# Modulation vectors and modulated input built in two halves of features, with TensorE sharing the summing

## The chip, the cores and the metric

One core of one Trainium2 chip runs the program. The metric is the device time of one execution in microseconds. The kernel is a hand-scheduled program: each engine (TensorE, VectorE, ScalarE, GpSimd, and SyncE for transfers) has its own list of instructions, and semaphores alone order them.

## The reference

One encoder layer over x (512 tokens, 1024 features, float32) with a condition vector c (1024). What matters here is its front:

```
cond = silu(c)
mod  = cond @ w_mod + b_mod            # 6 x 1024: sh_a, sc_a, g_a, sh_f, sc_f, g_f
u    = x * (1.0 + sc_a) + sh_a
proj = u @ w_in                        # fq, fk, fv, fgate, fforget (8 columns), sq, sk, sv
log_f = log_sigmoid(fforget + b_forget)   # cumulative sum biases the forgetting attention
```

After it come two kinds of attention (8 heads each), an output projection, a layer norm, a router, 16 experts of which each token uses 2, and a second layer norm. None of that computation is touched.

## The kernel before

**Tiling.** Features lie on partitions: the 1024 features of the input are 8 contraction tiles t of 128. `uT[:, t, :]` is u transposed (128 features x 512 tokens). The projection has seven groups of 512 columns (FQ, FK, SQ, SK, GATE, FV, SV), each made of 4 units; unit u needs 8 tiles and fills one PSUM bank (u % 4). Each float32 product is three float32r matmuls (`product`, issued at L972): high x high, high x low, low x high. So both operands are split: ScalarE writes the high part, VectorE (or GpSimd) the remainder.

**Streams.** SyncE loads 1 MB pieces into six RAW slots in the order of the list FRONT (`front_stream`). A "mod" piece is two contraction tiles of one 1024-wide segment of w_mod (24 pieces: 6 segments, 4 each). A "win" piece is four contraction tiles of one group of w_in (14 pieces, m = 2g and 2g+1). In FRONT the eight mod pieces of sc_a and sh_a come first, with x (2 MB) behind the third of them, then win 0 and 1; from then on two mod pieces stand ahead of each win piece. A slot is loaded again when `front_freed`, one counter for all pieces, has passed.

**Modulation.** For each mod piece VectorE multiplies two tiles by a per-partition scalar of cond and adds (`mod_piece`, L1340 and L1342, 128x1024 each). After four pieces TensorE multiplies the sum with a column of ones (`mod_column`, L956), which puts the segment's 1024 values into a PSUM column; VectorE adds the bias (L1365) into `modc`.

**Start.** TensorE first waits for `consts`, the last of GpSimd's constants (L524), turns the small vectors (L944), then x in 32 transposes (L949), 28 of them before the two columns of sc_a and sh_a. When both columns are in modc, ScalarE (L705) and VectorE (L1377) apply scale and shift out of PSUM for all eight tiles, ScalarE makes the high parts (L713, two tiles each) and VectorE the low ones (L1358). TensorE starts the projection when `uT_ready` and `uT_ready_d` count all eight tiles. GpSimd makes the low parts of win 0 and 1 (L531), VectorE the other twelve (L1352).

**Order in the projection.** TensorE goes through m = 0 to 13, four units times four tiles each (48 matmuls). After m = 1 come the eight forget columns as float32 matmuls on unsplit uT (L1026). Ahead of m = 3, 5, 7, 9 stands a mod column; ahead of m = 13 a transpose of modc (L995) and the first stick-breaking scores (L983, L986). ScalarE's `unit_out` (L738) and VectorE's `unit_low` (L1417) take units out of PSUM, GpSimd stores them (L539). VectorE computes the forget rows (`forget_rows`, L1394 to L1406) in the middle of this, ahead of win piece 4's low part; their end, `f_ready`, releases SyncE's loads for the first heads (`stream_head`, L386). ScalarE splits win piece m only when TensorE has finished with piece m-4 (`win_high`, L697).

Of the kernel before, what the change touches and what calls it, by code (L numbers as in the profile page):

```python
# [31 lines left out]
P = 128  # L32
D = 1024
T = 512
# [44 lines left out]

def front_stream():  # L80

    order = [("mod", n) for n in range(8)] + [("win", 0), ("win", 1)]
    for n in range(2, WIN_PIECES):
        mods = range(2 * n + 4, min(2 * n + 6, 24))
        order += [("mod", m) for m in mods] + [("win", n)]
    return order

FRONT = front_stream()

MOD_BEFORE = {2 * pos - 1: pos for pos in range(2, 6)}
FRONT_AT = {item: n for n, item in enumerate(FRONT)}

def build(nc, x, c, w_mod, b_mod, w_in, b_forget, out_norm_g, w_out, ln1_g, ln1_b,
# [8 lines left out]
    with ExitStack() as ctx:  # L104
# [82 lines left out]

        def mod_sum(pos):
            return RG[:, pos % 2 * D:(pos % 2 + 1) * D]

        fgt = [RQ[0:HEADS, 6144 + n * T:6144 + (n + 1) * T] for n in range(4)]
# [109 lines left out]
        def mod_bank(pos):  # L301

            return 7 if pos < 2 else 6
# [15 lines left out]
        for name in """rows_landed x_landed wf_landed bf_landed xr_landed br_landed wr_landed  # L319
            lnrow_landed lnrow0_landed consts cols_up cols_ready cond_exp cond_ready mod_summed mod_up mod_ready  # L320
            xT_up uT_ready f_up f_abs f_exp f_ready unit_done unit_ready unit_low gate_ready
# [5 lines left out]
            rconst routed_hot tables_ready idx_now rexp slots_ready prob_e  # L327
            gathered rows_up xT_high xT_ready silu_done h_ready h_up hT_high hT_ready y_out rows_stored
            front_split_h front_freed first_half_used uT_high uT_split_done rows_turned rows_copied mod_stored few_ready x1_ready pair_diag_ready sum_up
            ga_landed u2row_landed gf_landed wout_split wout_free raw_freed split_h split_l piece_used u2_made  # L330
            sp_exp row_set spare_cleared uT_ready_d gather_go u2T_ready_d fin_ask fin_got out_stored dve_step act_step pool_step""".split():
            S[name] = sem(name)
        front_landed = [sem(f"front_landed_{s}") for s in range(RAW_SLOTS)]
# [21 lines left out]

        def load_rows(engine, rows):
# [8 lines left out]
        def _(sp_):  # L365
            load_rows(sp_, ((COL_C, c), (COL_BMOD, b_mod)))

            for n, (kind, m) in enumerate(FRONT):
                if n == 3:
                    sp_.dma_start(x_tok, x_v).then_inc(S["x_landed"], 16)  # L370
                if n >= RAW_SLOTS:
                    sp_.wait_ge(S["front_freed"], n - RAW_SLOTS + 1)
                if kind == "mod":
# [7 lines left out]
                sp_.dma_start(dst, src).then_inc(front_landed[n % RAW_SLOTS], 16)  # L381
# [30 lines left out]
            sp_.wait_ge(S["front_freed"], len(FRONT))  # L412
# [76 lines left out]
        def _(pool):  # L489
            steps = [0]  # L490

            def step(ins):
# [5 lines left out]
            pool.memset(ident[:], 0.0)  # L498
# [5 lines left out]
            pool.memset(one_col[:], 1.0)  # L504
# [3 lines left out]
            pool.affine_select(out=ident[:], in_=ident[:], compare_op=ALU.not_equal, fill=1.0, base=0,  # L508
                               pattern=[[-1, P]], channel_multiplier=1)
# [17 lines left out]
            for m in range(2):  # L527
                n = FRONT_AT["win", m]
                pool.wait_ge(S["front_split_h"], m + 1)
                pool.wait_ge(S["front_freed"], n)  # L530
                pool.tensor_tensor(split_piece(m, 1), raw_piece(n % RAW_SLOTS), as_f32(split_piece(m, 0)),  # L531
                                   ALU.subtract).then_inc(S["front_freed"], 1)
# [14 lines left out]
            pool.wait_ge(S["front_freed"], len(FRONT))  # L547
# [131 lines left out]
        def _(act):  # L679
# [9 lines left out]
            def win_high(m):  # L689

                n = FRONT_AT["win", m]
                act.wait_ge(front_landed[n % RAW_SLOTS], 16 * (n // RAW_SLOTS + 1))
                if m >= SPLIT_SLOTS:
# [4 lines left out]
                               ).then_inc(S["front_split_h"], 1)  # L698

            win_high(0)  # L700

            act.wait_ge(S["mod_ready"], 2)
            def uT_even(t):
                act.wait_ge(S["xT_up"], t + 1)
                act.activation(uT[:, t, :], ps[:, t % 7, :], ACT.Identity,  # L705
                               scale=modc[:, SC_A * KT + t:SC_A * KT + t + 1],
                               bias=modc[:, SH_A * KT + t:SH_A * KT + t + 1]).then_inc(S["uT_ready"], 1)

            def uT_high(t):

                act.wait_ge(S["uT_ready"], t // 2 + 1)
                act.wait_ge(S["uT_ready_d"], t // 2 + 1)
                act.activation(uT_split[0][:, t:t + 2, :], uT[:, t:t + 2, :], ACT.Copy).then_inc(S["uT_high"], 1)  # L713

            for t in (0, 4):
                uT_even(t)
                uT_even(t + 2)
                uT_high(t)
                uT_high(t + 2)
# [9 lines left out]
            def unit_out(u):  # L729
                g, r = divmod(u, 4)  # L730
                if u == 4 * GATE:
                    act.wait_ge(S["mod_up"], 6)
                act.wait_ge(S["unit_done"], u + 1)
                src = ps[:, u % 4, :]
# [19 lines left out]
            for m in range(1, 4):  # L754
                win_high(m)
            for g in range(len(GROUP_COLS)):
                if 2 * g + 4 < WIN_PIECES:
# [1074 lines left out]
```

## Time and profile before

| | us |
|---|---|
| median of 3 runs | 1067.88 (1066.86 to 1069.93) |
| the profiled execution's own time | 1066.51 |
| its span, first to last instruction | 1064.8 |
| TensorE busy | 967.6 (91%) |
| VectorE busy | 849.2 (80%) |
| ScalarE busy | 578.9 (54%) |
| mean granted TensorE clock | 0.962 of 2.4 GHz |

Busy time is the sum of an engine's instructions and is an average over stages of different kinds. Matmuls are pipelined, so the time of a stream of them is read from start to start, not from the duration of one. All times below are microseconds from the start of the span.

### The profile page before, as it was taken

How to read it: one execution, taken by the hardware profiler on the slowest of the kernel's cores; microseconds unless marked ns; L12 is line 12 of the kernel's file. 1: busy time of each engine (PE TensorE's matmuls, PEld its weight loads, DVE VectorE, ACT ScalarE, POOL GpSimd, SP SyncE). 2: the span in 40 equal slices, each digit the busy share in tenths (PEclk: the TensorE clock that was granted, in tenths of full speed). 3: DMA queues.
4: the chain of work that ended last, by engine and by line, in shares of the span. 5: the costliest groups of instructions: out<-in, count | busy, mean ns of one | idle time of the engine just before them, and what ended most of it. 6: DMA issues, size and time to landing. Idle time of an engine off the chain costs nothing.

```text
span 1064.8 us, 12955 instructions
## 1 busy us (share of the span) xinstructions
PE 967.6 (91%) x4512; PEld 782.1 (73%) x4520; DVE 849.2 (80%) x742; ACT 578.9 (54%) x480; POOL 144.1 (14%) x168
## 2 busy tenths in 40 slices
PE   2598999999889992989999999999999999999975
PEld 2467888876666882778888888888888888888752
DVE  4689734468996557789998999999899999899866
ACT  0432222247665131477777777777777777777700
POOL 2310220031222351000000000000000000000012
PEclk9699999999999985899999999999999999999988
DMA  9898953165434424989999999999999999999625
GB/s 346 329 367 315 385 165 104 67 238 159 130 89 161 159 98 136 380 307 366 412 392 392 381 401 383 392 381 379 401 391 392 391 401 391 389 383 399 254 80 197
DMA packets 91260, 316.20 MB, mean 297 GB/s; under 512 B 7392, under 2 KB 7488, under 8 KB 91232
## 3 DMA queue, kind: packets, MB, share of 16 engines
q1 hardware_dynamic: 80144, 280.54, 70.2%
q0 software_dynamic: 7392, 25.80, 6.9%
q10 hardware_dynamic: 3696, 9.48, 2.2%
q8 instruction: 17, 0.28, 0.1%
q14 instruction: 11, 0.09, 0.0%
HBM read 290.08 MB, written 25.72 MB: 297 GB/s over the span
## 4 chain that ended last, share of the span: by engine, by line
PE 75%; DVE 14%; DMA 4%; issue 3%; ACT 2%; POOL 1%; SPq 1%; DVEq 0%; POOLq 0%; ACTq 0%
PE ps L972 67%; PE ps L1250 3%; DVE RG_f L1342 2%; DMA RAW_f<-in_w_mod_dram 2%; DVE RE_f32r L1472 2%; DVE RAW_f L1468 1%; PE ps L1198 1%; DVE RE_f32r L1473 1%; PE ps L986 1%; PE ps L956 1%; DVE nmax L1478 1%; DVE SPLIT_f32r L1352 1%; PE ps L1054 1%; PE ps L1076 1%; DMA RAW_f<-in_w_in_dram 1%
## 5 line engine op out<-in xcount | busy, mean ns | idle before, releaser
L972 PE MATMUL ps<-SPLIT_f32r,RE_f32r 128*128 128x512 f32 x2576 | 613.2, 393 | 8.2 <-DVE RE_f32r L1737 8.2
L972 PEld LDWEIGHTS ps<-SPLIT_f32r,RE_f32r 128*128 128x128 f32 x2576 | 484.2, 189 | 108.5 <-issue 6.0
L1718 DVE TENSOR_TENSOR SPLIT_f32r<-RAW_f,SPLIT_f32r 128x2048 fp32r<-128x2048 f32 x204 | 464.2, 2289 | 50.7 <-ACT SPLIT_f32r L870 47.3
L870 ACT ACTIVATE SPLIT_f32r<-RAW_f 128x2048 fp32r<-128x2048 f32 x204 | 391.3, 1920 | 158.2 <-PE ps L972 157.3
L972 PE MATMUL ps<-RA_f32r,SPLIT_f32r 128*128 128x512 f32 x320 | 103.6, 402 | 7.2 <-DVE RQ_f L1377 3.7
L972 PEld LDWEIGHTS ps<-RA_f32r,SPLIT_f32r 128*128 128x128 f32 x320 | 62.0, 194 | 21.9 <-ACT RQ_f L705 4.0
L638 POOL COPY row_now<-row_idx 128x1 int32 (+1 forms) x17 | 7.8, 461 | 480.9 <-PE ps L1250 480.9
L697 ACT ACTIVATE SPLIT_f32r<-RAW_f 128x2048 fp32r<-128x2048 f32 x14 | 26.6, 1910 | 82.5 <-DMA RAW_f<-in_w_in_dram 53.6
L972 PE MATMUL ps<-RE_f32r,SPLIT_f32r 128*128 128x512 f32 x160 | 63.9, 399 | 0.0
L1342 DVE SCALAR_TENSOR_TENSOR RG_f<-RAW_f,cond,RG_f 128x1024 f32<-128x1024 f32 x42 | 53.9, 1283 | 5.3 <-DMA RAW_f<-in_w_mod_dram 2.9
L1352 DVE TENSOR_TENSOR SPLIT_f32r<-RAW_f,SPLIT_f32r 128x2048 fp32r<-128x2048 f32 x12 | 27.5, 2290 | 27.8 <-ACT SPLIT_f32r L697 26.8
L899 ACT ACTIVATE RE_f32r<-ps 128x1024 fp32r<-128x1024 f32 x35 | 35.5, 1014 | 21.1 <-PE ps L1250 21.1
L1250 PE MATMUL ps<-ident,RA_f 128*128 128x128 f32 x280 | 38.0, 281 | 8.3 <-DMA RA_f<-u_rows,row_now 5.5
L1737 DVE TENSOR_TENSOR RE_f32r<-ps,RE_f32r 128x1024 fp32r<-128x1024 f32 x35 | 42.5, 1215 | 1.4 <-ACT RE_f32r L899 1.4
L1250 PEld LDWEIGHTS ps<-ident,RA_f 128*128 128x128 f32 x280 | 33.9, 144 | 12.9 <-DMA RA_f<-u_rows,row_now 5.6
L972 PE MATMUL ps<-SPLIT_f32r,RA_f32r 128*128 128x512 f32 x128 | 39.4, 389 | 0.0
L623 POOL DMA_INDIRECT RA_f<-u_rows,row_now x18 | 33.3, 1849 | 25.8 <-issue 25.5
L972 PEld LDWEIGHTS ps<-RE_f32r,SPLIT_f32r 128*128 128x128 f32 x160 | 31.1, 194 | 6.5
L570 POOL TENSOR_TENSOR SPLIT_f32r<-RAW_f,SPLIT_f32r 128x1024 fp32r<-128x1024 f32 x8 | 19.9, 2492 | 82.3 <-ACT SPLIT_f32r L817 82.3
L539 POOL DMA_DIRECT2D qk_rows<-RQ_f32r x32 | 19.3, 608 | 83.9 <-DVE RQ_f32r L1417 83.9
L780 ACT ACTIVATE RAW_f<-ps,nmax 128x128 f32<-128x128 f32 (+3 forms) x32 | 15.8, 520 | 22.7 <-DVE nmax L1478 20.7
L972 PEld LDWEIGHTS ps<-SPLIT_f32r,RA_f32r 128*128 128x128 f32 x128 | 24.0, 188 | 5.0
(244 smaller groups left out, 892.8 us busy)
## 6 DMA issues: line engine op xcount, KB each, us to landing
RAW_f<-in_w_gate_dram SPq DMA_DIRECT2D x68, 1024.0 KB, 7.3
RAW_f<-in_w_up_dram SPq DMA_DIRECT2D x68, 1024.0 KB, 7.5
RAW_f<-in_w_down_dram SPq DMA_DIRECT2D x68, 1024.0 KB, 7.1
RAW_f<-in_w_mod_dram SPq DMA_DIRECT2D x24, 1024.0 KB, 9.6
RAW_f<-in_w_in_dram SPq DMA_DIRECT2D x14, 1024.0 KB, 7.8
RQ_f32r<-qk_rows SPq DMA_DIRECT2D x40, 256.0 KB, 4.0
expert_rows<-RA_f ACTq DMA_DIRECT2D x18, 512.0 KB, 6.8
qk_rows<-RQ_f32r POOLq DMA_DIRECT2D x32, 256.0 KB, 5.9
```

The source lines that it names most:

```text
L570: pool.tensor_tensor(split_piece(piece, 1)[:, cs], raw_piece(4 + piece % 2)[:, cs], as_f32(split_piece(piece, 0)[:, cs]), ALU.subtract).th ...
L623: pool.indirect_dma_start(out=rows_in[0:n, :], out_offset=None, in_=u2_dram, in_offset=bass.IndirectOffsetOnAxis(ap=row_now[0:n, :], axis= ...
L697: act.activation(split_piece(m % SPLIT_SLOTS, 0), raw_piece(n % RAW_SLOTS), ACT.Copy).then_inc(S["front_split_h"], 1)
L870: act.activation(split_piece(n0 % SPLIT_SLOTS, 0), raw_piece(n0 % RAW_SLOTS), ACT.Copy).then_inc(S["split_h"], 1)
L899: act.activation(re_part(part), wide_bank(6), ACT.Copy).then_inc(done, 1)
L972: ins = pe.matmul(out, lhs[a], rhs[b], start=first and n == 0, stop=last and n == 2)
L1250: ins = pe.transpose(ps[:, 6 + t // 4, (t % 4) * P:(t % 4 + 1) * P], src[:, t * P:(t + 1) * P], ident[:])
L1342: step(dve.scalar_tensor_tensor(out=acc, in0=home[:, k, :], scalar=cond[:, 0, t:t + 1], in1=acc, op0=ALU.mult, op1=ALU.add))
L1352: dve.tensor_tensor(split_piece(m % SPLIT_SLOTS, 1), raw_piece(n % RAW_SLOTS), as_f32(split_piece(m % SPLIT_SLOTS, 0)), ALU.subtract).then ...
L1472: step(dve.tensor_copy(sp_split_part[n][0], sp_part[n]))
L1718: dve.tensor_tensor(split_piece(n0 % SPLIT_SLOTS, 1), raw_piece(n0 % RAW_SLOTS), as_f32(split_piece(n0 % SPLIT_SLOTS, 0)), ALU.subtract).t ...
L1737: dve.tensor_tensor(re_part(part + 1), wide_bank(6), as_f32(re_part(part)), ALU.subtract).then_inc(done, 1)
```

## The change

The two segments that u needs (sc_a, sh_a) are loaded as eight "early" pieces of 1 MB: four contraction tiles by 512 output features. Pieces 0 to 3 give both segments for features 0 to 511 (input tiles 0 to 3), pieces 4 to 7 for the rest. x comes in two halves of features. Of early pieces 0 to 3 VectorE sums two of the four tiles and TensorE multiplies the other two directly with cond (`early_share`: 8 matmuls with one column each). TensorE turns half of x, takes the first half's columns, and then multiplies tiles 0 to 3 of units 0 to 3 and, in banks 4 to 6, of units 4 to 6, before it takes tiles 4 to 7 of either. x is copied out of PSUM unmodulated; scale and shift are applied tile by tile afterwards, ScalarE writing the high part directly. The forget columns are 16 float32r matmuls on split operands. The late mod pieces follow the win pieces instead of preceding them, and their columns stand ahead of m = 5, 7, 9, 11. forget_rows moves behind the last win piece's low part, with a short `forget_take` in its old place. A slot's reload waits for the counter of its own kind (`mod_used`, `win_low_made`).

```
+MODS_AFTER = {3: 1, 4: 1, 5: 2, 6: 2, 7: 2, 8: 2, 9: 2, 10: 2, 11: 2}
+    order = [("early", 0), ("early", 1), ("win", 0), ("early", 2), ("early", 3), ("win", 2),
+             ("early", 4), ("early", 5), ("win", 1), ("early", 6), ("early", 7)]
+    for m in range(3, WIN_PIECES):
+        order += [("win", m)] + [("mod", n) for n in mods_after(m)]
+X_AT = (2, 5)                    # halves of x ahead of items 2 and 5
+MOD_BEFORE = {5: 2, 7: 3, 9: 4, 11: 5}
+def unit_bank(u):
+    return u % 4 + (4 if u // 4 == 1 else 0)
...
 SyncE, in the loop over FRONT:
+                    if old_kind == "win":
+                        sp_.wait_ge(S["win_low_made"], WIN_ORDER.index(old) + 1)
+                    else:
+                        sp_.wait_ge(S["mod_used"], old + 1)
+                    if old_kind == "early" and old < 4:
+                        sp_.wait_ge(S["early_used"], old + 1)
...
 GpSimd: ident made first, with a semaphore of its own (ident_made); low parts of win 0, 2 and 1
+            for m in WIN_ORDER[0:3]:
...
 ScalarE:
+            def uT_high(t):
+                if t % 4 == 0:
+                    act.wait_ge(S["early_ready"], t // 4 + 1)
+                    act.wait_ge(S["xT_act"], t // 2 + 2)
+                    act.wait_ge(S["xT_dve"], t // 2 + 2)
+                act.activation(uT_split[0][:, t, :], uT[:, t, :], ACT.Identity,
+                               scale=modc[:, SC_A * KT + t:SC_A * KT + t + 1],
+                               bias=modc[:, SH_A * KT + t:SH_A * KT + t + 1]).then_inc(S["uT_high"], 1)
+            xT_out(0); xT_out(2); win_high(0); uT_high(0..3); win_high(2)
+            xT_out(4); xT_out(6); win_high(1); uT_high(4..7); win_high(3)
...
 TensorE:
-            pe.wait_ge(S["consts"], 1)
+            pe.wait_ge(S["ident_made"], 1)
...
+            early_share(0)
+            early_share(1)
+            early_column(0, 0)
+            x_tiles(0)
+            early_share(2)
+            early_share(3)
+            early_column(0, 1)
+            pe.wait_ge(S["consts"], 1)
...
+            wait_piece(0)
+            for t in range(4):
+                pe.wait_ge(S["uT_split_done"], t + 1)
+                for u in range(4):
+                    ins = unit_tile(u, t)
+                if t == 0:
+                    x_tiles(1)
...
+            wait_piece(2)
+            for u in (4, 5, 6):
+                if u == 6:
+                    early_column(1, 0)
+                    early_column(1, 1)
+                for t in range(4):
+                    unit_tile(u, t)
+            wait_piece(1)
+            for t in range(4, KT):
+                pe.wait_ge(S["uT_split_done"], t + 1)
+                for u in range(4):
+                    ins = unit_tile(u, t)
...
+            for t in range(KT):
+                pe.matmul(ps[0:40, 7, :], w_forget_split[:, t, :], uT_split[0][:, t, :], start=(t == 0),
+                          stop=(t == KT - 1), skip_group_check=True)
+            for t in range(KT):
+                ins = pe.matmul(ps[0:HEADS, 7, :], w_forget_split[:, t, 0:HEADS], uT_split[1][:, t, :],
+                                start=False, stop=(t == KT - 1), skip_group_check=True)
...
+            wait_piece(3)
+            for u in (4, 5, 6):
+                for t in range(4, KT):
+                    ins = unit_tile(u, t)
+                ins.then_inc(S["unit_done"], 1)
+            pe.wait_ge(S["f_taken"], 1)
+            for t in range(KT):
+                ins = unit_tile(7, t)
...
+                    if m == 5:
+                        pe.wait_ge(S["unit_ready"], 8)
+                        pe.wait_ge(S["unit_low"], 8)
...
 VectorE:
+                for k in range(4 if half else 2):
+                    t = 4 * part + k
+                    if t == 0:
+                        step(dve.tensor_scalar(acc, home[:, k, :], cond[:, 0, 0:1], None, ALU.mult))
+                    else:
+                        step(dve.scalar_tensor_tensor(out=acc, in0=home[:, k, :], scalar=cond[:, 0, t:t + 1],
+                                                      in1=acc, op0=ALU.mult, op1=ALU.add))
...
+            def uT_low(t):
+                dve.wait_ge(S["uT_high"], t + 1)
+                step(dve.tensor_scalar(uT[:, t, :], uT[:, t, :], modc[:, SC_A * KT + t:SC_A * KT + t + 1],
+                                       modc[:, SH_A * KT + t:SH_A * KT + t + 1], ALU.mult, ALU.add))
+                dve.tensor_tensor(uT_split[1][:, t, :], uT[:, t, :], as_f32(uT_split[0][:, t, :]), ALU.subtract
+                                  ).then_inc(S["uT_split_done"], 1)
...
+            early_piece(0); early_piece(1); xT_out(1); xT_out(3); early_piece(2); early_piece(3); early_modc(0)
+            uT_low(0..3); w_forget_split (memset, copy, subtract)
+            early_piece(4); xT_out(5); xT_out(7); early_piece(5..7); early_modc(1); uT_low(4..7)
...
+            for m in range(3, WIN_PIECES):
+                win_low(m), then the mod pieces of mods_after(m), with the unit_low of finished units;
+                m == 4: unit_low(0..3) and forget_take(); m == 5: unit_low(4..6); m == 6: unit_low(7)
+            forget_rows()
```

## Rows read from the trace of the kernel before

**Rows 1.** The page's chain of work that ended last, shares by engine.

```profile
PE 75%; DVE 14%; DMA 4%; issue 3%; ACT 2%; POOL 1%; SPq 1%; DVEq 0%; POOLq 0%; ACTq 0%
```

**Rows 2.** The chain to 260 us in order of time: start, length, what.

```profile
34.36 3.59 PE ps L956 x16
...
102.64 12.77 PE ps L972 x48
115.42 1.68 PE ps L956 x16
117.09 21.93 PE ps L972 x96
...
208.00 0.11 PE ps L995
...
209.82 10.90 PE ps L972 x48
```

**Rows 3.** TensorE in order of time: start, length, line, what, [idle before <-releaser].

```profile
9.06 0.39 PE L944 MATMUL ps<-ident,col_stage 80*128 80x80 f32 x1 [9.06 <-POOL small L524]
18.69 4.81 PE L949 MATMUL ps<-ident,RQ_f 128*128 128x128 f32 x28 [9.23 <-DMA RQ_f<-in_x_dram]
...
43.85 0.77 PE L972 MATMUL ps<-RA_f32r,SPLIT_f32r 128*128 128x512 f32 x1 [3.66 <-DVE RQ_f L1377]
...
68.29 7.03 PE L1026 MATMUL ps<-RQ_f,w_forget 128*8 128x512 f32 x16
...
102.64 0.47 PE L972 MATMUL ps<-RA_f32r,SPLIT_f32r 128*128 128x512 f32 x1 [3.49 <-DVE RQ_f32r L1417]
```

**Rows 4.** TensorE by stretches: length, busy (x), granted clock, DMA share, GB/s.

```profile
18.00:20.00 2.00, 1.31 (x6) 1.00 1.01 406
...
28.00:30.00 2.00, 0.00 (x0) 0.68 1.02 405
...
46.00:48.00 2.00, 2.00 (x6) 0.50 1.02 410
...
50.00:52.00 2.00, 2.00 (x11) 1.00 0.00 0
```

**Rows 5.** VectorE in order of time, columns as in rows 3.

```profile
10.50 0.17 DVE L1323 TENSOR_TENSOR cond<-cond,cols 128x8 f32<-128x8 f32 x1
...
21.03 2.60 DVE L1342 SCALAR_TENSOR_TENSOR RG_f<-RAW_f,cond,RG_f 128x1024 f32<-128x1024 f32 x2 [2.74 <-DMA RAW_f<-in_w_mod_dram]
...
26.14 8.11 DVE L1342 SCALAR_TENSOR_TENSOR RG_f<-RAW_f,cond,RG_f 128x1024 f32<-128x1024 f32 x6 [0.19 <-DMA RAW_f<-in_w_mod_dram]
...
38.24 2.25 DVE L1377 TENSOR_SCALAR RQ_f<-ps,modc 128x512 f32<-128x512 f32 x3
...
43.89 2.36 DVE L1358 TENSOR_TENSOR RE_f32r<-RQ_f,RA_f32r 128x1024 fp32r<-128x1024 f32 x2
...
51.41 0.75 DVE L1340 TENSOR_SCALAR RG_f<-RAW_f,cond 128x1024 f32<-128x1024 f32 x1 [5.16 <-POOL SPLIT_f32r L531]
...
56.39 2.29 DVE L1352 TENSOR_TENSOR SPLIT_f32r<-RAW_f,SPLIT_f32r 128x2048 fp32r<-128x2048 f32 x1
...
67.98 2.48 DVE L1417 SCALAR_TENSOR_TENSOR RQ_f32r<-ps,RQ_f32r 128x512 fp32r<-128x512 f32 x4 [1.49 <-ACT RQ_f32r L738]
...
75.46 0.74 DVE L1394 TENSOR_SCALAR RQ_f<-ps,bf_col 8x512 f32<-8x512 f32 x1 [0.25 <-PE ps L1026]
...
84.18 0.42 DVE L1406 CAST f_split<-RQ_f 8x512 bf16<-8x512 f32 x1
```

**Rows 6.** ScalarE and GpSimd in order of time, columns as in rows 3.

```profile
33.99 1.91 ACT L697 ACTIVATE SPLIT_f32r<-RAW_f 128x2048 fp32r<-128x2048 f32 x1 [23.96 <-DMA RAW_f<-in_w_in_dram]
...
38.24 1.45 ACT L705 ACTIVATE RQ_f<-ps,modc 128x512 f32<-128x512 f32 x2 [2.35 <-DVE modc L1365]
...
35.98 4.52 POOL L531 TENSOR_TENSOR SPLIT_f32r<-RAW_f,SPLIT_f32r 128x2048 fp32r<-128x2048 f32 x1 [26.98 <-ACT SPLIT_f32r L697]
```

**Rows 7.** SyncE's issues in order of time.

```profile
180.15 0.33 SPq L386 DMA_DIRECT2D RAW_f32r<-qk_rows  x1
```

More of the change, by code:

```diff
@@ L368, in _ @@
             for n, (kind, m) in enumerate(FRONT):
-                if n == 3:
-                    sp_.dma_start(x_tok, x_v).then_inc(S["x_landed"], 16)
+                if n in X_AT:
+                    half = X_AT.index(n)
+                    cs = slice(half * 512, (half + 1) * 512)
+                    sp_.dma_start(x_tok[:, :, cs], x_v[:, :, cs]).then_inc(x_landed[half], 16)
                 if n >= RAW_SLOTS:
-                    sp_.wait_ge(S["front_freed"], n - RAW_SLOTS + 1)
-                if kind == "mod":
+                    old_kind, old = FRONT[n - RAW_SLOTS]
+                    if old_kind == "win":
[4 more added lines that the diff above has]
+                        sp_.wait_ge(S["early_used"], old + 1)
+                if kind == "early":
+                    half, seg, part = early_place(m)
+                    at = EARLY_SEGMENTS[seg] * D + half * 512
+                    src = w_mod_v[:, 4 * part:4 * part + 4, at:at + 512]
+                    dst = tiles(raw_piece(n % RAW_SLOTS), 4)
+                elif kind == "mod":
                     seg, part = MOD_ORDER[m // 4], m % 4
@@ new lines, in x_tiles @@
+            def x_tiles(half):
+                pe.wait_ge(x_landed[half], 16)
+                if half:
+                    pe.wait_ge(S["xT_act"], 2)
+                    pe.wait_ge(S["xT_dve"], 2)
+                for t in range(4 * half, 4 * half + 4):
+                    for b in range(TB):
+                        ins = pe.transpose(ps[:, 4 + t % 4, b * P:(b + 1) * P], x_tok[:, b, t * P:(t + 1) * P],
+                                           ident[:])
+                    ins.then_inc(S["xT_up"], 1)
@@ new lines, in early_share @@
+            def early_share(n):
+                _, seg, part = early_place(n)
+                at = FRONT_AT["early", n]
+                home = tiles(raw_piece(at), 4)
+                pe.wait_ge(raw_landed[at], 16)
+                if n == 0:
+                    pe.wait_ge(S["cond_ready"], 1)
+                for k in (2, 3):
+                    for t in range(4):
+                        col = 4 * seg + t
+                        ins = pe.matmul(ps[:, EARLY_BANK[0], col:col + 1], home[:, k, t * P:(t + 1) * P],
+                                        cond[:, 0, 4 * part + k:4 * part + k + 1], start=(n == 0 and k == 2 and t == 0),
+                                        stop=False, skip_group_check=True)
+                ins.then_inc(S["early_used"], 1)
@@ L952, in mod_column, with early_column @@
+            def early_column(half, seg):
+                pe.wait_ge(S["early_summed"], 2 * half + seg + 1)
+                for t in range(4):
+                    col = 4 * seg + t
+                    ins = pe.matmul(ps[:, EARLY_BANK[half], col:col + 1], early_sum(half, seg)[:, t * P:(t + 1) * P],
+                                    one_col[:], start=(half == 1), stop=True, skip_group_check=True)
+                if seg == 1:
+                    ins.then_inc(S["early_up"], 1)
             def mod_column(pos):
-                pe.wait_ge(S["mod_summed"], pos + 1)
+                pe.wait_ge(S["mod_summed"], pos - 1)
@@ new lines, in _ @@
+            step(dve.tensor_copy(w_forget_split[:, :, 0:HEADS], w_forget[:]))
+            dve.tensor_tensor(w_forget_split[:, :, 32:40], w_forget[:], as_f32(w_forget_split[:, :, 0:HEADS]),
+                              ALU.subtract).then_inc(S["wf_split"], 1)
+            early_piece(4)
+            xT_out(5)
+            xT_out(7)
+            for n in (5, 6, 7):
+                early_piece(n)
+            early_modc(1)
+            dve.wait_ge(S["xT_act"], 4)
+            for t in range(4, KT):
+                uT_low(t)
```

326 lines of the change are left out of this document (173 added, 153 removed).

## The prediction

> **What bounds the kernel now.** I read the chain of work that ended last first. Three quarters of the span are TensorE [rows 1], so the question is where TensorE's first long stream starts and what interrupts it. The chain in order of time answers that [rows 2, 5]: to 34 us the modulation weights arrive and VectorE sums them; then come the mod columns (34.36), the scaling and splitting of x, and from 43.85 us on nearly only matmuls. TensorE's own timeline [rows 3] gives the start of the projection, 43.85, and its interruptions; its end is 220.72 (209.82 + 10.90 [rows 2]). These 177 us can be written as a sum, and the change edits its terms:
>
> - 28 units x 8 tiles x 3 = 672 matmuls. 96 of them take 21.93 [rows 2], 0.2284 each: 153.5.
> - A low clock at the start. The 96 matmuls of m = 0 and 1 take 68.29 - 43.85 = 24.4, not 21.9: 2.5 lost. The granted clock is 0.50 (1.2 GHz) at 46 to 48 and 1.00 (2.4 GHz) at 50; it had fallen at 28 to 30, after TensorE had stood idle [rows 4].
> - The forget columns: 7.03 from 68.29, 7.0 [rows 3].
> - Four mod columns of 1.68: 6.7 [rows 2].
> - The turned modc and first scores, 208.00 to 209.82: 1.8.
> - One stall of 3.5, ended at 102.64 [rows 3], and 12.77 - 10.97 = 1.8 of low clock right behind it [rows 2].
>
> 43.85 + 153.5 + 2.5 + 7.0 + 6.7 + 1.8 + 3.5 + 1.8 = 220.65; the trace says 220.72. What follows the projection (heads, output, experts) starts from its end, and the change leaves that code alone.
>
> **When the first product can start.** Transfers first. Their landings as the engines saw them: x complete (with three mod pieces ahead of it in the queue, the 5th MB) at 18.69 [rows 3]; the 6th MB at 21.03; the 8th at 26.14 [rows 5]; the 11th, win piece 0, at 33.99 [rows 6]. So MB number k lands at about 5.3 + 2.6k. The new order has early 0, early 1, half of x, win 0, early 2, early 3, half of x, win 2, early 4, early 5, win 1, early 6, early 7: early 1 at 10.5, x's first half at 13.1, win 0 at 15.7, early 3 at 21, x's second half at 23.5, win 2 at 26, early 7 at 39. The rows of the new pieces are 2 KB, as w_in's are; the DMA engines ran at 405 to 410 GB/s while both sizes were in flight [rows 4], so I price them alike.
>
> Behind early 3's landing, at 21.0, stands a chain (each priced by its nearest row):
>
> - VectorE: two 128x512 multiply-adds. No such row from SBUF is there; half a 1024-wide one is 1.30 / 2 = 0.65, the 512-wide unit_low is 2.48 / 4 = 0.62 [rows 5], a whole 1024-wide one would be the upper bound, 1.3. I take 0.68 with the hand-over: 22.4. Ahead of it VectorE has only early 0 to 2 (1.3 each) and two copies, done by 20.
> - TensorE: 8 shares with one column each, beside VectorE, then 4 for the column. 16 such took 1.68 at full clock and 3.59 at low [rows 2]: 0.105 or 0.22 each. At full clock 0.4 plus hand-over: 23.0.
> - VectorE's two bias adds, 0.3: 23.3.
> - ScalarE's high part of tile 0: 0.73 was paid for such a tile out of PSUM [rows 6]; I take 0.7: 24.0.
> - VectorE's tile 0: tensor_scalar 0.4 (half of L1340's 0.75 for a 1024-wide one from SBUF, 0.37, is the lower bound; 2.25 / 3 = 0.75 for one out of PSUM the upper [rows 5]) and subtract 2.36 / 4 = 0.6: 25.1.
>
> Win 0 is ready by then: split high at 17 to 19 (1.91), low on GpSimd to 23.5 (4.52) [rows 6]. cond must be there for the shares; now it is there at 10.7 [rows 5] after a turn that waited for GpSimd's constants at 9.06 [rows 3]. That wait shrinks to the identity alone; I count nothing for it, as early 3 is late last. **First product at 25.1, where it was 43.85.** If every link costs its upper bound and the clock is low, it is 28.5; if early 3's sums hide the shares fully and the links are short, 24.
>
> The clock weighs here. The trace shows full clock granted with TensorE at rest until 28 and at 18 to 20 as it began with x [rows 4], so I price shares and transposes at 2.4 GHz. "TensorE: Matmul & The Clock Gate" of the Trainium skill, "What's actually happening", says that the array is at 1.2 GHz when it has been idle and is raised only by sustained work; by that the shares and columns ahead of the first product would cost some 1 to 1.5 us more. The measurement of this case disagrees at the start of the program and agrees at 46 to 48.
>
> **TensorE's list after that, term by term.**
>
> - 672 matmuls: 153.5, unchanged.
> - Low clock at the start: shares and transposes leave TensorE half idle between 10 and 25, so I keep 2.5. Lower bound 0; upper bound 5, if tile by tile work holds it down longer.
> - The second half of x, 16 transposes, now stands inside the stream: 4.81 / 28 = 0.172 each [rows 3], 2.75. They were ahead of the stream before. x's second half landed at 23.5, so no wait.
> - Early columns of half 1: 8 x 0.105 = 0.8.
> - Forget columns: 16 float32r matmuls at 0.2284, 3.65 instead of 7.0. The float32 ones cost 0.44 each; the row that stands nearest to the new kind is the product's.
> - Four mod columns 6.7; turned modc and scores 1.8.
> - The stall before m = 4 (5.3 with its clock loss): gone, below.
> - Small waits at the twelve new hand-overs: 1.5, a judgement between 0 and 6.
>
> 25.1 + 153.5 + 2.5 + 2.75 + 0.8 + 3.65 + 6.7 + 1.8 + 1.5 = 198.3. Against 220.7 that is 22.4 less.
>
> At one column the shares are all weight loading. The same page, "Back-to-back issue gap", gives the isolated gap as N / 2.4 + 2.5 ns, 2.9 ns for one column, and warns that with weight loads the pair sets the pace; by the formula alone 32 shares would cost 0.1 us, by the row's 0.105 us each they cost 3.4, of which only the last 8 can matter here.
>
> **Does anything starve it?** I walked the new lists against each other with the same prices.
>
> - *Win 2* lands at 26; ScalarE has it at 28, GpSimd at 32.6; TensorE wants it after 48 matmuls and the transposes, at 41. *Win 1* lands at 34, low at 41, wanted at 50.
> - *Half 1 of the features.* VectorE waits for the transposes of x's second half (33), then sums early 5 to 7 with 4 tiles each: 2.7 per piece, 42.6. TensorE takes the columns after units 4 and 5, at 46.7. Then ScalarE and VectorE need 1.9 to the first split tile, 49.7; TensorE is busy with unit 6 to 50.4. Each further tile costs VectorE about 1.1 and TensorE 2.7. Covered by 0.7 us; without the cover I pay the difference, 1 to 3 us.
> - *Before unit 7* TensorE waits for forget_take (bank 7). VectorE has before it: low part of win 3 and 4 (2.29 each), mod 8 and 9 (2.6 each), four unit_low (0.62 each): 66.7. TensorE arrives at 73.
> - *Mod columns.* They now need pieces that follow the win piece in the queue: mod 11 before m = 5. VectorE has it at 74, TensorE arrives at 90. The later ones: win piece m waits for TensorE's m-4, so its low part is ready some 5 us after that, two mod pieces 5.3 later, and TensorE is 3 pieces, 33 us, away.
> - *VectorE in all*: per piece 2.3 + 5.3 + 2.5 = 10.1, TensorE 11.0 to 12.6. It keeps up, and starts with a lead of 15 us.
> - *forget_rows late.* It takes 75.46 to 84.60, 9.1 [rows 5]. Now it starts behind win 13's low part, about 4.5 after TensorE's m = 9 (151): ready at 165. SyncE's six loads for the first heads, the stick head's and w_out queue behind it; issuing one takes 0.33 [rows 7]. They were at the stick head's load at 180.15, use at 208 [rows 2, 7]; now issue at about 170, use at 185. That is 15 us less the loads' own 5 or so; behind SyncE's wait stand only these loads.
>
> **The rivals.**
>
> *B, the start is later.* The chain behind early 3 has eight hand-overs between three engines, and the half-0 copies of x sit in VectorE's list ahead of early 2. Cond late, a low clock over the first 60 matmuls, and links at their upper bounds give 28.5 + 2.5 and 3 us of tile-by-tile waits: 7 to 9 us less gain, 1052 to 1054. For it: low clock appears after each rest of TensorE [rows 4]. Against: 15 us of slack in everything but this chain.
>
> *C, the mod columns stall.* If DMA or VectorE falls behind, TensorE waits at m = 5, 7, 9 or 11, and each wait costs its length and the clock behind it, as 3.5 + 1.8 did. Two or three such: 12 us, 1057. Against: the walk above.
>
> *D, slower than before.* forget_rows behind the last low part is on the way to SyncE's loads. If f_ready comes at the end of the projection instead of at 165 (VectorE held in unit_low by GpSimd's stores, ScalarE by its wait for forget's absolute values), the first scores wait inside TensorE's list ahead of m = 13 and all heads with them. It decides against the change when f_ready is later than about 177 + 22 = 199, and then, with 5 us for loads, gives 1070. VectorE's 34 us of spare time between m = 9 and 13 speak against it.
>
> *E, nothing moves.* A later stage has a bound that doesn't depend on the front, so it takes up the gain. TensorE is the chain to the end [rows 1], and expert weights wait for the heads to finish, so I see no such bound.
>
> **Numbers.** The profiled execution took 1066.5 for a span of 1064.8; 1066.5 - 22.4 = 1044.1. The median of the runs shown is 1.4 higher than that execution, so 1045.5. Chances: forecast (gain 18 to 27) 65%, B 21%, C 7%, D 4%, E 3%. Range: low from a start at 24 and neither clock loss nor small waits (1.1 + 2.5 + 1.5 less, 1040.4), high into B's end, 1054. A change of 0.3% (3.2 us) is about what measurement can tell from none: faster 0.93, same 0.03, slower 0.04.
>
> **What would show it.** Right: first product at 24 to 27 and last at 196 to 201; no idle time over 1 us of TensorE between; forget columns near 3.7; x's second half in the stream near 2.8. Wrong: an idle row before a mod column (C), before the scores at m = 13 (D), between tiles 0 to 3 (B), or a gap after the projection larger than before (E). If the start of the heads moves by 22 and the total doesn't, the idea of a chain that simply slides is wrong.

## The result and the profile after

The changed kernel takes 1056.72 us (median of 4 runs, 1055.73 to 1060.40) against 1068.09 for the kernel before: a ratio of 0.9901, 95% interval 0.9878 to 0.9925. Between the medians that is 11.4 us. The forecast was 22.4 and the range began at 1040 and ended at 1054, so the direction was right and the gain was half of what was forecast.

The profiled execution took 1055.94, its span is 1054.2. The page's chain by engine, where [rows 1] stood:

```profile
PE 80%; DVE 14%; issue 3%; DMA 1%; ACT 1%; POOL 0%; DVEq 0%; ACTq 0%; POOLq 0%
```

DMA fell from 4% to 1%: TensorE and VectorE no longer wait for the modulation weights. The chain in order of time, the counterpart of [rows 2] (start, length, what):

```profile
21.64 4.79 DVE RG_f L1467
26.45 0.76 DVE RG_f L1467
...
27.32 1.88 PE ps L1029 x8
...
59.31 15.36 PE ps L1054 x60
74.67 1.84 PE ps L1115 x8
76.51 1.85 PE ps L1118 x8
78.36 24.48 PE ps L1054 x108
102.84 1.68 PE ps L1038 x16
104.52 21.93 PE ps L1054 x96
...
199.09 10.90 PE ps L1054 x48
```

The last product ends at 209.99 instead of 220.72, 10.7 earlier; from there to the end of the execution both kernels need 845.8 to 845.9 (1066.51 - 220.72, 1055.94 - 209.99). The rest slides as forecast. From 59 us to the last product there is no wait in this chain, and the forget columns cost 1.84 + 1.85 = 3.69. The waits that are missing from the forecast all lie ahead of 60 us; behind them only a stretch of low clock is left (60 products in 15.36 instead of 13.7). TensorE's own rows there (start, length, line, what, [idle before <-releaser]), the counterpart of [rows 3]:

```profile
7.40 6.96 PE L1019 MATMUL ps<-cond,RAW_f 128*128 128x1 f32 x32 [2.50 <-DVEq L1454]
14.22 1.85 PE L1029 MATMUL ps<-one_col,RG_f 128*128 128x1 f32 x8
15.92 3.65 PE L1004 MATMUL ps<-ident,RQ_f 128*128 128x128 f32 x16
19.37 6.83 PE L1019 MATMUL ps<-cond,RAW_f 128*128 128x1 f32 x32
27.32 1.86 PE L1029 MATMUL ps<-one_col,RG_f 128*128 128x1 f32 x8 [1.12 <-DVEq L1470]
...
31.85 0.77 PE L1054 MATMUL ps<-RA_f32r,SPLIT_f32r 128*128 128x512 f32 x1 [2.67 <-DVE RE_f32r L1522]
...
36.31 1.91 PE L1004 MATMUL ps<-ident,RQ_f 128*128 128x128 f32 x16
...
48.90 0.67 PE L1054 MATMUL ps<-RA_f32r,SPLIT_f32r 128*128 128x512 f32 x1 [2.49 <-DVE RQ_f L1503]
...
58.26 1.05 PE L1029 MATMUL ps<-one_col,RG_f 128*128 128x1 f32 x8 [1.28 <-DVEq L1470]
```

Three things stand here that the forecast didn't have. The first product comes at 31.85, not at 25.1. TensorE waits 2.5 at 46 to 49 and 1.3 at 57. And one share of 8 matmuls is 16 records (32 records for two pieces, 6.96): 0.217 a record, twice the full-clock price of [rows 2], where 16 records took 1.68.

What VectorE did in the same time, the counterpart of [rows 5]:

```profile
20.74 6.47 DVE L1467 SCALAR_TENSOR_TENSOR RG_f<-RAW_f,cond,RG_f 128x512 f32<-128x512 f32 x3
...
31.01 0.69 DVE L1522 TENSOR_TENSOR RE_f32r<-RQ_f,RA_f32r 128x512 fp32r<-128x512 f32 x1
...
34.57 4.95 DVE L1522 TENSOR_TENSOR RE_f32r<-RQ_f,RA_f32r 128x512 fp32r<-128x512 f32 x1
...
40.78 6.54 DVE L1467 SCALAR_TENSOR_TENSOR RG_f<-RAW_f,cond,RG_f 128x512 f32<-128x512 f32 x3
...
52.55 5.59 DVE L1467 SCALAR_TENSOR_TENSOR RG_f<-RAW_f,cond,RG_f 128x512 f32<-128x512 f32 x7
```

Seven multiply-adds take 5.59 at 52.55, but three take 6.47 at 20.74 and 6.54 at 40.78; one subtract takes 0.69 at 31.01 and the same instruction 4.95 at 34.57. GpSimd in the same time:

```profile
21.24 4.63 POOL L575 TENSOR_TENSOR SPLIT_f32r<-RAW_f,SPLIT_f32r 128x2048 fp32r<-128x2048 f32 x1 [11.40 <-ACT SPLIT_f32r L741]
34.29 4.68 POOL L575 TENSOR_TENSOR SPLIT_f32r<-RAW_f,SPLIT_f32r 128x2048 fp32r<-128x2048 f32 x1 [8.42 <-ACT SPLIT_f32r L741]
40.31 4.89 POOL L575 TENSOR_TENSOR SPLIT_f32r<-RAW_f,SPLIT_f32r 128x2048 fp32r<-128x2048 f32 x1 [1.34 <-ACT SPLIT_f32r L741]
```

Each long VectorE instruction (4.79 at 21.64, 4.95 at 34.57, 4.97 at 40.78) begins inside a GpSimd subtract and ends 0.55 to 0.56 behind it. The idle column of the page shows nothing of this: the instruction counts as busy while it stands.

### The profile page after: what moved, and what is told of

Its sections match the earlier page's. It is cut to its first block, busy times and chain, and to the rows that moved or that the text cites. A ratio compares the mean times of both kernels' runs of the same rounds, so it can differ in the third digit from the quotient of the medians.

```text
span 1054.2 us, 13140 instructions
## 1 busy us (share of the span) xinstructions
PE 978.3 (93%) x4584; PEld 796.3 (76%) x4584; DVE 864.4 (82%) x767; ACT 580.9 (55%) x484; POOL 149.8 (14%) x169
## 4 chain that ended last, share of the span: by engine, by line
PE 80%; DVE 14%; issue 3%; DMA 1%; ACT 1%; POOL 0%; DVEq 0%; ACTq 0%; POOLq 0%
PE ps L1054 70%; PE ps L1380 3%; DVE RG_f L1467 2%; DVE RE_f32r L1652 2%; DVE RAW_f L1648 1%; DVE RE_f32r L1653 1%; PE ps L1068 1%; DVE nmax L1658 1%; DVE RE_f32r L1522 1%; PE ps L1019 1%; PE ps L1185 1%; PE ps L1207 1%; PE ps L1038 1%; DVE RAW_f L1666 1%; DVE stats L1734 1%
## 5 line engine op out<-in xcount | busy, mean ns | idle before, releaser
L1485 DVE SCALAR_TENSOR_TENSOR RV_f<-RAW_f,cond,RV_f 128x1024 f32<-128x1024 f32 x28 | 35.9, 1283 | 1.3 <-DVE RV_f L1485 0.2
L788 ACT ACTIVATE RQ_f32r<-ps 128x512 fp32r<-128x512 f32 x16 | 9.6, 599 | 33.3 <-PE ps L1054 24.6
```

The lines of the kernel that those rows point to most:

```text
L1485: step(dve.scalar_tensor_tensor(out=acc, in0=home[:, k, :], scalar=cond[:, 0, t:t + 1], in1=acc, op0=ALU.mult, op1=ALU.add))
```

## The experiments

Theory L: while a GpSimd instruction with two inputs in SBUF runs, a VectorE instruction with two inputs in SBUF is kept out until it has ended; I call this the lock. Rival M: transfers or something else stretch these VectorE instructions. Theory K: TensorE's clock is really low from the program's start; rival N: at full clock a one-column matmul simply costs 0.217 there. Theory S: besides the lock, TensorE's shares are a chain nearly as long as VectorE's sums.

**All three low parts on VectorE** (GpSimd's loop over win 0, 2, 1 is left out):

```
             early_piece(3)
+            win_low(0)
             early_modc(0)
...
             for t in range(4):
                 uT_low(t)
+            win_low(2)
...
             early_modc(1)
+            win_low(1)
```

> The low parts of win pieces 0, 2 and 1 are made by VectorE instead of GpSimd: win 0 behind the sums of early 3, win 2 behind tile 3's low part, win 1 behind the second half's bias add. VectorE gets 6.9 us more work. Theory L (a GpSimd two-input instruction keeps VectorE's two-input instructions out until it ends; three times 4.0 to 4.3 us in the changed kernel): no VectorE instruction of 512 columns over 1 us is left before 60 us, the sums of early 3 end near 23.2 instead of 27.2, the first product moves only from 31.85 to about 30.8, because TensorE's own shares end at 26.2, and TensorE's waits at 46 and 57 disappear with the low clock behind them: last product near 201.5, 1048 to 1050 in all. Rival M (memory or transfer contention stretches those VectorE instructions, whatever GpSimd does): they stay long and the added 6.9 us of VectorE work makes it 1058 to 1063.

Measured 1048.57 (1046.78 to 1049.36), ratio to before 0.9814 (0.9795 to 0.9833): 8.1 faster than the changed kernel by the medians, although VectorE does 6.9 us more. In the two traces the products end 6.9 apart (209.99 and 203.10). Its VectorE rows:

```profile
20.72 2.44 DVE L1462 SCALAR_TENSOR_TENSOR RG_f<-RAW_f,cond,RG_f 128x512 f32<-128x512 f32 x3
23.48 2.29 DVE L1491 TENSOR_TENSOR SPLIT_f32r<-RAW_f,SPLIT_f32r 128x2048 fp32r<-128x2048 f32 x1 [0.32 <-DVE RG_f L1462]
...
33.27 0.69 DVE L1517 TENSOR_TENSOR RE_f32r<-RQ_f,RA_f32r 128x512 fp32r<-128x512 f32 x1
...
37.43 2.33 DVE L1462 SCALAR_TENSOR_TENSOR RG_f<-RAW_f,cond,RG_f 128x512 f32<-128x512 f32 x3
```

The same three multiply-adds take 2.44 instead of 6.47, with the DMA engines as busy as before (share 1.05 in both from 10 to 30). Rival M is refuted. The first product came at 30.55 (30.8 expected), TensorE's waits at 46 and 57 are gone, a new one of 1.04 that was not expected stands ahead of tile 4; last product 203.1 where 201.5 was expected. One long VectorE instruction is left, and it is early: the first multiply of early 0 takes 1.34 at 7.33, where the same form takes 0.48 at 20.20. GpSimd fills a constant then (head_sel, up to 8.41 in the changed kernel's trace).

**GpSimd's low parts in quarters** (L's rule, looked at by itself):

```
-                pool.tensor_tensor(split_piece(m, 1), raw_piece(slot), ...)
+                for q in range(4):
+                    qs = slice(512 * q, 512 * q + 512)
+                    ins = pool.tensor_tensor(split_piece(m, 1)[:, qs], raw_piece(slot)[:, qs], ...)
```

> GpSimd makes the same three low parts in four instructions of 512 columns each instead of one of 2048. Theory L: VectorE gets in between the quarters, so no VectorE instruction of 512 columns lasts longer than about 2 us, but four of them per low part are long, and the total lost stays near 4 us each; time 1054 to 1058. Rival M: one instruction of nearly 5 us per low part remains.

One run, 1055.19. Min/median/max of VectorE's multiply-adds in ns, 15 to 60 us, then VectorE's and TensorE's rows at the first low part:

```profile
L1470 DVE SCALAR_TENSOR_TENSOR RG_f<-RAW_f,cond,RG_f x17: 750/752/1668, 20.7 to 52.9; 128x512 f32<-128x512 f32 x17
20.74 4.09 DVE L1470 SCALAR_TENSOR_TENSOR RG_f<-RAW_f,cond,RG_f 128x512 f32<-128x512 f32 x3
...
19.37 3.91 PE L1022 MATMUL ps<-cond,RAW_f 128*128 128x1 f32 x32
```

The first product came at 29.48, 2.4 earlier than in the changed kernel, partly for another reason: TensorE's list is unchanged, yet its second pair of shares took 3.91 instead of 6.83 (0.122 a record), so the clock was up for most of it. The products end 3.0 earlier (207.0), but 848.2 follow them instead of 845.9, so this one time says little. "SBUF — State Buffer" of the Trainium skill, "SBUF: two separate sides", states the rule: the port pair that VectorE and GpSimd share is an exclusive lock held for the whole instruction, also against a VectorE instruction with two SBUF inputs if GpSimd's reads SBUF. The traces agree: 4.79 and 4.95 where 0.76 and 0.69 are the prices without it.

**Only one part moved.** In the first kernel the low part of win 0 is VectorE's (its line as above) and GpSimd keeps win 2 and 1; in the second it is the other way round.

> Only the low part of win 0 moves from GpSimd to VectorE; win 2 and 1 stay on GpSimd. Theory L: the first long VectorE instruction (4.8 us among the sums of early 3) goes, the two later ones stay; the first product comes at 30.6, as in the run with all three moved, but the second half's lateness stays: 1055 to 1056.5, a gain of about 1.3 against the changed kernel. If the first lock is what costs most, as its place on the path of the first product suggests: 1051 to 1053.

Measured 1057.62 (1055.32 to 1059.69), ratio 0.9904 (0.9884 to 0.9924): above the 1055 to 1056.5 expected, and the four runs spread as the changed kernel's do. The first product came at 30.57. In its profile (1055.32) the products end 1.1 earlier than in the changed kernel, near the 1.3 expected, but the times don't tell it from nothing.

> The counterpart: the low parts of win 2 and 1 are VectorE's, that of win 0 stays on GpSimd. Theory L: first product stays at 31.85, TensorE's waits at 46 and 57 and the low clock behind them go; 1049 to 1051, so this half is worth 6 to 7 of the 8.1 us. Rival: with the first half as late as before, the second half has no slack and stalls anyway: 1054 or more.

Measured 1049.90 (1049.49 to 1054.07), ratio 0.9838 (0.9814 to 0.9862): 6.8 of the 8.1 us by the medians, 6.5 of 6.9 by the end of the products. TensorE's rows in that kernel:

```profile
27.28 1.87 PE L1030 MATMUL ps<-one_col,RG_f 128*128 128x1 f32 x8 [1.10 <-DVEq L1471]
51.72 1.84 PE L1030 MATMUL ps<-one_col,RG_f 128*128 128x1 f32 x16
```

Both columns of the second half run in one piece, with no wait between or ahead of them; in the changed kernel they took 56.03 to 59.31. So the first lock, on the very path to the first product, is worth about 1 and the two later ones nearly 7. The first is worth so little because TensorE's second pair of shares, at the low clock, ends at 26.2 with or without it: its columns start at 26.04 in the kernel with all three parts moved and at 26.05 with the first alone. Where the clock rose in time, in the kernel with the quarters, that floor was gone.

**Shares off, shares halved.** First the shares out of the changed kernel (`range(4)` for all early pieces on VectorE, no `early_share`):

> TensorE's shares are taken out: VectorE sums all four tiles of early 0 to 3, GpSimd still makes the low parts of win 0, 2 and 1. If the shares are worth what they cost VectorE (8 more instructions of 0.76), the first product moves from 31.85 to about 33 and the time to 1057 to 1059. If TensorE's shares at 3.5 us a piece are as long a chain as VectorE's sums, it comes out within 1.5 us of the changed kernel.

Measured 1060.63 (1059.57 to 1062.25), ratio 0.9931 (0.9911 to 0.9952): 3.9 slower than the changed kernel, more than either expectation. The first product came at 35.31, 3.5 later: VectorE has eight more multiply-adds, four of them for early 2 and 3, and the sums of these end at 30.68 instead of 27.21. Sharing is worth this much where VectorE is late.

Then, with all low parts on VectorE, win 1's ahead of the bias add:

```
+            win_low(1)
             early_modc(1)
-            win_low(1)
```

> As the run with all three low parts on VectorE, but the low part of win 1 stands ahead of the second half's bias add, where VectorE waited 2.2 us for TensorE's columns, instead of behind it. Theory L's picture of the second half (VectorE's list is all that is late there): TensorE's wait of 1.04 us ahead of tile 4 goes and nothing else changes, 1047 to 1048. If the columns are then late by it instead: no change, 1048.6.

Measured 1049.55 (1047.99 to 1050.13), not to be told from the kernel without this step (1048.57). In its profile the small vectors landed 0.9 late and the first product came 1.25 late; from first to last product it takes 171.7 where the kernel with all three parts moved takes 172.6, and the wait ahead of tile 4 is 0.43 instead of 1.04. The trace shows a gain of 0.9 in that stretch; the times show none.

And with one tile shared instead of two:

```
-                for k in (2, 3):
+                for k in (3,):
...
-                for k in range(4 if half else 2):
+                for k in range(4 if half else 3):
```

> Beside that, TensorE shares one tile of early 0 to 3 instead of two, VectorE sums three. Theory S (with the lock gone the two chains to the first column pair differ: TensorE's shares at 1.2 GHz end at 26.0, VectorE's sums at 23.2): TensorE's chain gets shorter by 1.75 us a piece, VectorE's longer by 0.76 a piece, sums end at about 23.7, first product at 28.2 instead of 30.55, total 1045 to 1046.5. If the shares are not what is late (the transposes or copies of x are), the first product stays at 30 to 31 and VectorE's extra work shows as 1048 or more.

Measured 1047.91 (1046.56 to 1048.93, 5 runs), ratio 0.9811 (0.9796 to 0.9826), 8.8 faster than the changed kernel. The first product:

```profile
18.37 1.26 PE L1014 MATMUL ps<-cond,RAW_f 128*128 128x1 f32 x8
21.08 1.05 PE L1014 MATMUL ps<-cond,RAW_f 128*128 128x1 f32 x8 [1.45 <-DMA RAW_f<-in_w_mod_dram]
23.50 1.87 PE L1024 MATMUL ps<-one_col,RG_f 128*128 128x1 f32 x8 [1.37 <-DVEq L1465]
28.55 0.76 PE L1049 MATMUL ps<-RA_f32r,SPLIT_f32r 128*128 128x512 f32 x1 [3.17 <-DVE RE_f32r L1517]
```

28.55, 2.0 earlier than with two tiles (28.2 expected): with the lock gone the shares were what was late, as S says. These shares ran at a clock that was up in part (1.26 and 1.05 for 8 records each); at 0.217 a record the last would still end ahead of its column at 23.50. The total came 1.4 above the upper expectation; its last product, at 200.2, is 2.9 ahead of the first experiment's. This is the best version of the study by its median, though its runs overlap those of the kernel with all three parts moved and two shares.

**Dummy transposes.** First 24 transposes of the identity added to the changed kernel while TensorE waits for cond:

```
+            for _n in range(12):
+                pe.transpose(ps[:, 2, 0:P], ident[:], ident[:])
             pe.wait_ge(S["rows_landed"], 80)
...
+            for _n in range(12):
+                pe.transpose(ps[:, 2, 0:P], ident[:], ident[:])
```

> 24 transposes of the identity into an unused bank are added on TensorE, 12 ahead of the turn of the small vectors and 12 behind it, while it waits for cond. Theory K (TensorE starts at 1.2 GHz although the row of granted clock says 1.00 from the start): the dummies themselves take 0.22 us at first and 0.107 after some time, and if the clock is up by 7.4 us the share records take 0.11 instead of 0.217, the shares of early 2 and 3 end near 24 and not 26.2. As VectorE's sums end at 27.2 all the same, the first product moves by at most 1 us: 1055 to 1057. Rival N (0.217 is what a weight load of a one-column matmul costs while transfers run, at full clock): the records stay at 0.217 whatever the dummies take.

Measured 1057.75 (1057.13 to 1057.91), no gain and 0.75 above the range expected. In its trace the shares of early 3 end at 23.2 (near 24 expected) and the first product comes at 31.20, 0.65 earlier. TensorE by stretches in it (length, busy, granted clock, DMA share, GB/s):

```profile
1.00:4.00 3.00, 2.38 (x11) 1.00 0.38 77
...
7.40:9.50 2.10, 2.10 (x16) 0.87 1.09 354
10.00:13.70 3.70, 3.54 (x17) 0.50 1.06 388
15.30:18.70 3.40, 3.40 (x17) 0.50 1.05 387
18.75:20.80 2.05, 2.05 (x17) 0.89 1.07 392
...
36.40:38.00 1.60, 1.60 (x16) 1.00 1.05 388
```

and its records:

```profile
1.62 2.82 PE L994 MATMUL ps<-ident 128*128 128x128 f32 x12 [1.62 <-POOL ident L545]
...
5.14 1.67 PE L998 MATMUL ps<-ident 128*128 128x128 f32 x12
7.38 2.12 PE L1023 MATMUL ps<-cond,RAW_f 128*128 128x1 f32 x16 [0.57 <-DVEq L1458]
10.16 3.57 PE L1023 MATMUL ps<-cond,RAW_f 128*128 128x1 f32 x16 [0.66 <-DMA RAW_f<-in_w_mod_dram]
...
15.30 3.65 PE L1008 MATMUL ps<-ident,RQ_f 128*128 128x128 f32 x16
```

A transpose takes 0.105 at 36.4 with 1.00 granted and 3.65 / 16 = 0.228 at 15.3 with 0.50. At 1.62 it takes 2.82 / 12 = 0.235, the price of the low clock, and the row of that stretch says 1.00. A share of 16 records takes 2.12 (0.13 each) right behind the dummies and 3.57 (0.22) at 10 to 13.7, where the row has 0.50. So N is refuted: 0.22 is the price at 1.2 GHz. And the value 1.00 ahead of the first change that the clock's row shows is no measurement here: the engine worked at the low rate under it. In the kernel before it is the same. All of x's transposes stand under 1.00 there, at two rates:

```profile
20.50:21.50 1.00, 1.00 (x6) 1.00 0.99 397
21.50:22.50 1.00, 1.00 (x10) 1.00 1.06 422
```

So the 1.00 of [rows 4] at 18 to 20 was no measurement either, and the 0.172 of [rows 3] is a mean of both rates. "TensorE: Matmul & The Clock Gate" of the Trainium skill, "What's actually happening", has the array's low clock as its default. The rates of the first records agree: 0.235 a transpose in this trace, 0.217 a record of the shares in the changed kernel's.

Then dummies into the one-share kernel, where TensorE waits for the first split tile, and in the last kernel those ahead of cond as well:

```
             early_column(0, 1)
             pe.wait_ge(S["consts"], 1)
+            for _n in range(12):
+                pe.transpose(ps[:, 2, 0:P], ident[:], ident[:])
```

> As the one-share kernel, with 12 transposes of the identity into an unused bank on TensorE behind the second column pair, in the 2.7 us in which it waits for the first split tile. Theory K (low clock at the start of the products is a cost of its own, about 1.5 to 2.5 us): 12 x 0.22 = 2.6 fit into the wait, the rate of the products rises earlier, and the time falls by 0.5 to 1.5 against the one-share kernel. If the low rate has nothing to do with what TensorE did before: same or 0.5 slower.

Measured 1048.10 (1047.62 to 1049.05), ratio 0.9810 (0.9794 to 0.9825): nothing, where 0.5 to 1.5 was expected. The dummies took 2.80, the first product came at 28.90 and its 12 matmuls took 5.3, still at the low rate: the dummies did not bring the clock up, so this run doesn't test what the low clock costs.

> As the last one, and 24 more such transposes ahead of cond as in the earlier dummy run. Theory K: the first shares run at 0.11 a record instead of 0.217 and again fall to 0.217 by 10 us, as the earlier run showed, so the transposes of x start up to 0.5 us earlier; the first product moves by 0 to 1 us against the last kernel, the time by 0 to 1.

Measured 1048.81 (1048.46 to 1049.04), ratio 0.9817 (0.9802 to 0.9833): nothing either, but for another reason, by its rows:

```profile
28.73 0.47 PE L1055 MATMUL ps<-RA_f32r,SPLIT_f32r 128*128 128x512 f32 x1 [0.52 <-DVE RE_f32r L1523]
31.55 1.91 PE L1003 MATMUL ps<-ident,RQ_f 128*128 128x128 f32 x16
...
48.87 1.05 PE L1028 MATMUL ps<-one_col,RG_f 128*128 128x1 f32 x8 [0.99 <-DVEq L1471]
53.93 0.47 PE L1055 MATMUL ps<-RA_f32r,SPLIT_f32r 128*128 128x512 f32 x1 [1.15 <-DVE RE_f32r L1523]
```

Here the first 12 products took 2.8 (28.73 to 31.55) at full clock, where the one-share kernel needs 4.7 (28.55 to 33.22). The 1.9 gained is taken back by two waits, 0.99 and 1.15, for VectorE's sums and tile 4 (the one-share kernel has one, of 0.41), and the products end at 200.4 in place of 200.2: with the lock gone, VectorE's list for the second half is just as long as TensorE's. K is right, and taking the low clock off the first products brings nothing in this kernel.

**Forget columns as before**, in the one-share kernel (8 float32 matmuls on uT for the 16 float32r ones):

> The one-share kernel with the forget columns taken back to eight float32 matmuls on unsplit operands, as in the kernel before. They stand in TensorE's stream with nothing beside them: 7.0 instead of 3.7 us, so 3.0 to 3.6 slower than the one-share kernel, 1051 to 1051.5. If VectorE's list (forget_take ahead of unit 7) is what sets the time there, less than 1.

Measured 1049.87 (1049.66 to 1052.07), ratio 0.9824 (0.9808 to 0.9841): 2.0 slower by the medians, and 3.5 by the end of the products (203.59 against 200.04 for the start of the first attention score). The columns took 7.03 instead of 3.7. By the trace the term is about as forecast, 3.35; the medians show less than the 3.0 to 3.6 expected, and their spreads (2.4 in each kernel) are too wide to settle it.

## Why the prediction was wrong

The step that failed is the pricing of two engines' lists side by side: the prediction let GpSimd's low parts run beside VectorE's sums, each at the price it had alone, and the runs showed that each of the three low parts adds 4.0 to 4.3 us to VectorE's list. With the parts on VectorE the median is 1048.57: this takes back 8.1 of the 11.2 us between the forecast of 1045.5 and the measured 1056.72. A second step that failed is the price of the one-column matmuls, set at a quarter of what they took ahead of the first product. The form of the sum held; the start, the second half's columns and the 1.5 for small waits didn't.

**The start, 25.1 forecast, 31.85 measured: 6.8.** Along the chain as it was written:

- *Bias add, high part, tile 0: 2.1 forecast, 2.6 measured* (29.2 to 31.85).

**From first to last product, 173.2 forecast, 178.1 measured: 4.9.** Second half of x in the stream 1.7 (2.75 forecast), forget columns 3.69 (3.65), low clock at the start 1.7 (2.5), and nothing between m = 4 and the end (the stall was forecast to go, and went). Missing were: the wait of 2.5 at 46.2, with 24 products behind it in 7.1 instead of 5.5 (1.65 of low clock); the second half's columns in 3.3 instead of 0.8; 60 products behind those in 15.36 instead of 13.7 (1.66 again). Less the 1.5 set aside for small waits, this is the difference. Of the columns' 2.5 about 1.0 is the halved price (without a wait they take 1.84) and 1.3 is a wait. The two waits and the low clock behind them have one cause, VectorE 8.4 us late by the two later locks (4.26 and 4.2); the walk under "half 1 of the features" had it 0.7 ahead. With those locks gone these waits are gone, and a smaller one, 0.58 ahead of tile 4, takes their place: 6.8 of the 8.1 us.

**The clock.** The prediction weighed what the Trainium skill says under "What's actually happening" against a row of 1.00 granted and believed the row. The records' rates agree with the Trainium skill and not with the row: 0.217 for each record from 7.4 to 14.2. The difference was priced at 1 to 1.5 us, too little because it came from the halved price of the shares.

**The rivals.** B (a later start, 1052 to 1054) named the right place and was still 2.7 us too fast, its start of 28.5 3.4 us too early; its parts were low clock and hand-overs, and it had no mechanism of 4 us in it. Neither it nor C had the lock. C fell: stalls came at the second half's features, not at m = 5 to 11, where there are none. D fell: no wait stands ahead of the scores at m = 13. E fell: the rest slid.

## What to carry to other kernels

Before two engines' lists are laid side by side, ask which instructions of VectorE and GpSimd read SBUF, those with two inputs first: here they didn't overlap, they added, and the one that started second showed up as a long busy instruction, not as idle. A subtract of 2.29 us on VectorE was cheaper than one of 4.6 on the "free" GpSimd. When a price is taken from a group of records, divide by the operations that the code issues, not by the records; and check a granted clock against the rate of the records under it before it is believed.
